# A two-layer encoder trunk: the recurrent mixer's order and ends, and a norm whose first squares are added on VectorE

**Trace summary.** How to read it: one execution, slowest core, us unless ns; L and a number is a source line. 1 busy time by engine, 2 the same in 40 slices (tenths; PEclk the granted TensorE clock), 3 DMA queues, 4 the chain that set the end, 5 groups by cost and what they waited for, 6 DMA issues and landing times.

```text
span 3717.2 us, 53190 instructions; the slowest of 8 cores (3709.9 to 3717.2 us)
## 1 busy us (share of the span) xinstructions
PE 3639.4 (98%) x18680; PEld 1739.2 (47%) x18680; DVE 1848.5 (50%) x3218; ACT 1244.9 (33%) x2207; POOL 251.8 (7%) x384
## 2 busy tenths in 40 slices
PE   7999999999999999999999999999999999999998
PEld 2444444444456544444444444444445554444443
DVE  4647623132677775232266575222257777623225
ACT  3325421111577543101143253111147755410103
POOL 0000000000033200000000000000003330000000
PEclk9999999999999999999999999999999999999999
DMA  6455124341112012211245111112111111112212
GB/s 149 71 111 137 35 47 101 57 102 35 35 24 47 24 35 65 61 34 35 43 117 132 38 44 37 35 35 46 35 35 24 31 39 35 35 35 39 41 34 91
DMA packets 74047, 204.94 MB, mean 55 GB/s; under 512 B 4288, under 2 KB 39232, under 8 KB 57664
## 3 DMA queue, kind: packets, MB, share of 16 engines
q0 software_dynamic: 34496, 142.62, 21.0%
q1 hardware_dynamic: 39296, 58.92, 4.8%
HBM read 292.75 MB, written 34.60 MB: 88 GB/s over the span
## 4 chain that ended last, share of the span: by engine, by line
PE 83%; DVE 7%; ACT 6%; issue 2%; DMA 1%; DVEq 0%; ACTq 0%; SPq 0%; POOLq 0%
PE ps L542 33%; PE ps L516 26%; PE ps L477 8%; PE ps L563 6%; PE ps L587 4%; PE ps L464 2%; DVE work L1074 2%; PE ps L491 1%; ACT work L864 1%; DVE hT_sb L942 1%; ACT L864 1%; ACT work L760 1%; DVE work L1089 1%; DVE work L1115 1%; ACT work L840 1%
## 5 line engine op out<-in xcount | busy, mean ns | idle before, releaser
L542 PE MATMUL ps<-hT_sb,slot 128*128 128x512 bf16 x5632 | 1219.2, 379 | 0.0
L516 PE MATMUL ps<-aT_sb,slot 128*128 128x512 bf16 x4864 | 1063.5, 379 | 6.3 <-DVE xT_sb L1009 4.3
L542 PEld LDWEIGHTS ps<-hT_sb,slot 128*128 128x128 bf16 x5632 | 551.1, 98 | 664.5
L516 PEld LDWEIGHTS ps<-aT_sb,slot 128*128 128x128 bf16 x4864 | 475.2, 98 | 578.6 <-issue 10.7
L1018 DVE TENSOR_TENSOR aT_sb<-ps,work 128x512 bf16<-128x512 f32 x352 | 243.0, 691 | 935.8 <-PE ps L542 934.4
L819 ACT ACTIVATE work<-ps 128x512 f32<-128x512 f32 x352 | 210.0, 597 | 1394.1 <-PE ps L542 1385.0
L1009 DVE TENSOR_TENSOR xT_sb<-ps,xT_sb 128x512 f32<-128x512 f32 x640 | 428.0, 687 | 418.5 <-PE ps L516 418.3
L587 PE MATMUL ps<-hT_sb,slot 128*128 128x512 bf16 x1536 | 351.4, 382 | 11.7 <-ACT work L850 8.5
L477 PE MATMUL ps<-hT_sb,slot 128*128 128x512 bf16 x1536 | 344.6, 383 | 7.3 <-DVE hT_sb L942 6.3
L760 ACT ACTIVATE work<-xT_sb 128x512 bf16<-128x512 f32 x432 | 246.4, 620 | 249.0 <-DVE xT_sb L1009 185.0
L942 DVE SCALAR_TENSOR_TENSOR hT_sb<-xT_sb,cst_sb,work 128x512 bf16<-128x512 f32 x368 | 250.0, 745 | 127.4 <-ACT work L771 127.4
(11 more groups left out here) (95 smaller groups left out, 2231.0 us busy)
## 6 DMA issues: line engine op xcount, KB each, us to landing
slot<-wp POOLq DMA_DIRECT2D x108, 1024.0 KB, 8.5
xT_sb<-xT SPq DMA_DIRECT2D x32, 512.0 KB, 9.6
slot<-hat POOLq DMA_DIRECT2D x16, 1024.0 KB, 5.2
outT<-xT_sb SPq DMA_DIRECT2D x32, 512.0 KB, 3.0
slot<-wp POOLq DMA_DIRECT2D x16, 768.0 KB, 8.9
hat<-work SPq DMA_DIRECT2D x32, 256.0 KB, 12.2
hat<-work SPq DMA_DIRECT2D x16, 512.0 KB, 9.1
work<-xT SPq DMA_DIRECT2D x2, 2048.0 KB, 12.3
```

Source lines behind the costliest of these rows:

```text
L516: mm = e.matmul(ps, lhsT=slot[:, kc, mo * 128:(mo + 1) * 128], rhs=aT[:, kc, tsl(tt)], start=(kc == 0), stop=(kc == nkc - 1))
L542: mm = e.matmul(ps, lhsT=slot[:, kc, co:co + 128], rhs=hT[:, kc, tsl(tt)], start=(kc == 0), stop=(kc == 7))
```

**Old kernel.**

| | before |
|---|---|
| time, median | 3718.84 us (lowest 3718.12 us) |
| profiled execution: its time, and the span of its slowest core | 3718.8 us, 3717.2 us |
| TensorE (PE) busy | 3639.4 us, 98% of the span |
| weight loads (PEld) busy | 1739.2 us, 47% |
| VectorE (DVE) busy | 1848.5 us, 50% |
| ScalarE (ACT) busy | 1244.9 us, 33% |
| GpSimd (POOL) busy | 251.8 us, 7% |
| chain that ended last, by engine | PE 83%, DVE 7%, ACT 6%, issue 2%, DMA 1% |
| DMA | 204.94 MB, mean 55 GB/s |

**Computes.**

```python
D_MODEL, BATCH, SEQ, DEPTH, D_FF, EPS = 1024, 16, 2048, 2, 2816, 1e-6

def rmsnorm(x, g):
    xf = x.astype(jnp.float32)
    y = xf * lax.rsqrt(jnp.mean(xf * xf, axis=-1, keepdims=True) + EPS)
    return (y * g.astype(jnp.float32)).astype(x.dtype)

def hgrn2_mixer(h, w_in, w_out, g_norm, lb):
    q, f, i, og = jnp.split(h @ w_in, 4, axis=-1)
    q = jax.nn.silu(q.astype(jnp.float32))
    g = lbf + (1.0 - lbf) * jax.nn.sigmoid(f.astype(jnp.float32))   # forget gate
    k = 1.0 - g
    logg = jnp.log(g)
    ...                                  # chunks: decayed state, attention inside the chunk
    o = rmsnorm(o, g_norm)               # per head
    return (o * jax.nn.silu(og)) @ w_out

def swiglu(h, w_in, w_out):
    a, b = jnp.split(h @ w_in, 2, axis=-1)
    return (jax.nn.silu(a) * b) @ w_out

def reference(x, mem, ...):
    for i in range(DEPTH):
        h = rmsnorm(x, norm_mix[i])
        x = x + (short_conv_mixer(h, ...) if i % 2 == 0 else hgrn2_mixer(h, ...))
        x = x + memory_cross_attn(rmsnorm(x, norm_xattn[i]), rmsnorm(mem, norm_mem[i]), ...)
        x = x + swiglu(rmsnorm(x, norm_ffn[i]), ffn_w_in[i], ffn_w_out[i])
    return rmsnorm(x, final_norm)
```

**Change tried.** There are five parts.

- Norm: for the four tiles ahead of each feed-forward and the first two tiles ahead of the recurrent mixer (`paired`), the first four squares are written in float32, added on VectorE by three additions (`norm_add`, the last one rounds to bfloat16), and TensorE adds five operands instead of eight.
- The mixer's loop: the first half of a unit's attention (`attend(j - 1, 0)`) moves behind the projection `project(j, 2, 0)`; ScalarE computes the small exponential `dco` behind the long one instead of ahead of it; a hyperbolic tangent of one column is computed into a new small buffer ahead of the wait for `d_k`; GpSimd also waits for `d_q`.
- The mixer's ends: the last unit's second attention half moves behind an output tile, the ring of banks starts anew and widens to eight banks earlier; at its head the last output tile of layer 0's feed-forward and the norm sum of the tile before the last are given fixed banks.
- The feed-forward runs in groups of 8, 6 and 8; the early squares of the next sequence's first norm are ordered with the sums.
- Some scratch buffers get other places.

```diff
-FFN_GROUPS = ((0, 8), (8, 8), (16, 6))
+FFN_GROUPS = ((0, 8), (8, 6), (14, 8))
+def paired(name, tt):
+    return name in ("ffn0", "ffn1") or name == "mix1" and tt < 2
...
             else:
                 squares(s, l, hook, tt, 0, 4)
+                if paired(hook, tt):
+                    add("nadd", s, l, (hook, tt))
             out(s, l, name, 1, nkc, tt)
             if early:
                 sums(s + 1, 0, "mix0", tt - 1)
-            squares(s, l, hook, tt, 0 if early else 4, 8)
+                squares(s, l, hook, tt, 0, 4)
+            squares(s, l, hook, tt, 4, 8)
...
-            for c in range(8):
-                pe.wait_ge("nrm_sq", (key, c))
-                e.matmul(ps, lhsT=onesb[:], rhs=nrm_q(key, c), start=(c == 0),
+            for c in (("sum", 4, 5, 6, 7) if nrm_paired(key) else range(8)):
+                if c == "sum":
+                    pe.wait_ge("nrm_add", (key, 3))
+                else:
+                    pe.wait_ge("nrm_sq", (key, c))
+                e.matmul(ps, lhsT=onesb[:], rhs=nrm_q(key, c), start=(c in ("sum", 0)),
                          stop=(c == 7)).then_inc(*inc("nrm_mm", (key, c)))
...
         def out_tile(slot, s, l, name, p, nkc, tt):
+            fixed = l == 0 and name == "ffn2" and tt == NT - 1
-                ps = take(("out",) + key, ("o_x", key))
+                ps = take(("out",) + key, ("o_x", key), 4 * p + mo if fixed else None)
...
                 if j >= 1:
                     turn_k(j - 1)
-                    attend(j - 1, 0)
                 project(j, 2, 0)
                 if j >= 1:
+                    attend(j - 1, 0)
                     attend(j - 1, 1)
                     outer(j - 1, 0)
...
             ring["banks"] = [0, 1, 2, 3]
+            ring["n"] = 0
...
             attend(n, 0)
+            out_tile(sl[1], s, 1, "hgrn", 1, 8, 0)
             attend(n, 1)
-            out_tile(sl[1], s, 1, "hgrn", 1, 8, 0)
...
             square_sums(n)
+            ring["banks"] = list(range(8))
...
-                norm_sums((s,) + info)
+                norm_sums((s,) + info, 7 if info == ("mix1", NT - 2) else None)
...
                 e.activation(out=h_E, in_=h_L, func=AF.Exp, scale=-1.0).then_inc(*inc("a_en", (s, n)))
-                e.activation(out=dco[:, 8 * (n % 2):8 * (n % 2) + 8], in_=dl[:], func=AF.Exp).then_inc(*inc("a_d", (s, n)))
                 act.wait_ge("a_en", (s, n))
                 e.activation(out=h_L, in_=h_L, func=AF.Exp).then_inc(*inc("a_eb", (s, n)))
+                e.activation(out=dco[:, 8 * (n % 2):8 * (n % 2) + 8], in_=dl[:], func=AF.Exp).then_inc(*inc("a_d", (s, n)))
...
                 act.wait_ge("h_f", (s, j))
+                e.activation(out=tiny[:, 0:1], in_=cc("gn", 0), func=AF.Tanh)
                 if j >= 1:
                     act.wait_ge("d_k", (s, j - 1))
...
+        def norm_add(key):
+            for i in range(1, 4):
+                dve.wait_ge("nrm_sq", (key, i))
+                if i > 1:
+                    dve.wait_ge("nrm_add", (key, i - 1))
+                e.tensor_tensor(out=nrm_q(key, "sum") if i == 3 else nrm_part(key, 0), in0=nrm_part(key, 0), in1=nrm_part(key, 1),
+                                op=ALU.add).then_inc(*inc("nrm_add", (key, i)))
...
                         pool.wait_ge("a_d", (s, n))
+                        pool.wait_ge("d_q", (s, n))
```

More of the change, by code:

```diff
@@ L328, in emit @@
     carry = sb("carry", [128, 4], F32)
+    tiny = sb("tiny", [128, 2], F32)
     dl = sb("dl", [128, 8], F32)
@@ L362, in nrm_q_at, with nrm_paired, nrm_part @@
             return 12 + c % 4
+        if nrm_paired(key):
+            lo = 21 if key[1] in ("ffn0", "ffn1") else 33.0625
+            return {"sum": 44.0625, 4: 45.0625, 5: lo + 1, 6: lo + 2, 7: lo}[c]
         return 40.0625 + c if c < 6 else (22 if key[1] in ("ffn0", "ffn1") else 34.0625) + c - 6
+    def nrm_paired(key):
+        return paired(key[1], key[2])
+    def nrm_part(key, i):
+        return wf(40.0625 + 2 * i, 512)
     def nrm_f(key):
@@ L369, in nrm_q @@
         return wb(nrm_q_at(key, c), 512)
-    MEMN_AT = (24, 0)
+    MEMN_AT = (24.0625, 0)
+    KVT_AT = (8.0625, 8)
+    STAGE_AT = (16.0625, 16)
     STAGES = (2, 4)
@@ L379, in memraw, with kvT @@
     def memraw(c):
-        return wf(8, 4096)[:, c * 512:(c + 1) * 512]
-    def kvT(d, m0, n):
-        return wb(8, 4096)[:, d * 512 + m0:d * 512 + m0 + n]
+        return wf(8.0625, 4096)[:, c * 512:(c + 1) * 512]
+    def kvT(l, d, m0, n):
+        return wb(KVT_AT[l], 4096)[:, d * 512 + m0:d * 512 + m0 + n]
     def stage(l, n):
-        return wb(16 + 4 * (n % STAGES[l]), 2048)
+        return wb(STAGE_AT[l] + 4 * (n % STAGES[l]), 2048)
     def hat_to(l, kv, n, h):
@@ L401, in xstage @@
         return wf(16 * tt, 4096)[:, c * 512:(c + 1) * 512]
-    vcar = [wf(4, 514), wf(32, 514)]
+    vcar = [W[:, 1024 + 514 * i:1024 + 514 * (i + 1)] for i in range(2)]
     silu_buf = [wf(32, 512), wf(34, 512)]
-    expP = [wb(24 + i, 512) for i in range(8)]
+    expP = [wb(25 + i, 512) for i in range(8)]
     hT_T = wf(0, 1024)
@@ L502, in fold @@
                     if kv == "k":
-                        mm = e.matmul(ps, lhsT=slot[:, 2 * h + dk, c * 128:(c + 1) * 128], rhs=kvT(2 * h + dk, 0, 512),
+                        mm = e.matmul(ps, lhsT=slot[:, 2 * h + dk, c * 128:(c + 1) * 128], rhs=kvT(l, 2 * h + dk, 0, 512),
                                       start=(dk == 0), stop=(dk == 1))
                     else:
-                        mm = e.matmul(ps, lhsT=kvT(2 * h + dk, c * 128, 128), rhs=slot[:, 2 * h + dk, :],
+                        mm = e.matmul(ps, lhsT=kvT(l, 2 * h + dk, c * 128, 128), rhs=slot[:, 2 * h + dk, :],
                                       start=(dk == 0), stop=(dk == 1))
@@ L704, in hgrn @@
             norm_sums((s, "xa1", 2))
-            ring["banks"] = list(range(8))
         pe.wait_ge("setup", 0)
@@ L749, in norm_ready, with claim @@
                 act.wait_ge("o_x", (s,) + stage_of + (c // 4, tt, c % 4))
+        def claim(at, freed):
+            if at in chain:
+                act.wait_ge(*chain[at])
+            chain[at] = freed
         def norm_squares(key, cs):
@@ L755, in norm_squares @@
                 norm_ready(key, c)
[L756 to L760, removed]
+                if nrm_paired(key) and c < 4:
+                    if c == 0:
+                        claim(44.0625, ("nrm_mm", (key, "sum")))
+                    for at in (0, 1):
+                        claim(40.0625 + 2 * (c > 0) + at, ("nrm_add", (key, max(c, 1) if c else 3)))
+                    dst = nrm_part(key, int(c > 0))
+                else:
+                    claim(nrm_q_at(key, c), ("nrm_mm", (key, c)))
+                    dst = nrm_q(key, c)
+                e.activation(out=dst, in_=norm_src(key, c), func=AF.Square).then_inc(*inc("nrm_sq", (key, c)))
         def norm_root(key):
@@ L798, in keys_values @@
                 act.wait_ge("pe_pkv", (l, kv, d))
-                e.activation(out=kvT(d, 0, 512), in_=bank(bank_of(("pkv", l, kv, d))), func=AF.Copy).then_inc(*inc("pkv0", (l, kv, d)))
+                e.activation(out=kvT(l, d, 0, 512), in_=bank(bank_of(("pkv", l, kv, d))), func=AF.Copy).then_inc(*inc("pkv0", (l, kv, d)))
         def fold(l, kv, cb):
@@ L990, in keys_values @@
                 dve.wait_ge("pe_pkv", (l, kv, d))
-                e.tensor_copy(out=kvT(d, 0, 512), in_=bank(bank_of(("pkv", l, kv, d)))).then_inc(*inc("pkv1", (l, kv, d)))
+                e.tensor_copy(out=kvT(l, d, 0, 512), in_=bank(bank_of(("pkv", l, kv, d)))).then_inc(*inc("pkv1", (l, kv, d)))
         def fold(l, kv, cb):
@@ L1226, in vector_program @@
                     tables()
+            elif kind == "nadd":
+                norm_add((s,) + info)
             elif kind == "lb":
@@ L1334, in sync_program @@
         for s in range(NSEQ):
-            e.dma_start(out=wf(8, 4096).rearrange("p (c m) -> p c m", c=8)[:, :, s * MEM:(s + 1) * MEM],
+            e.dma_start(out=wf(8.0625, 4096).rearrange("p (c m) -> p c m", c=8)[:, :, s * MEM:(s + 1) * MEM],
                         in_=md[s].rearrange("(c p) m -> p c m", p=128)).then_inc(*inc("mem", 0, 16))
```

**Outcome.** The kernel needs nearly the same time, 0.47% less.

The changed kernel takes 3702.26 us (median; lowest 3700.11 us) against 3720.83 us of the kernel before in the same comparison (lowest 3718.12 us): a ratio of 0.9953, with a 95% interval from 0.994 to 0.9966. It is about half a per cent faster, outside its uncertainty and far from 2%.

What follows compares the result with a forecast made beforehand. The prediction took TensorE, busy for 3639.4 of 3717.2 us, to bound nearly the whole kernel. From 3719 us it took 16 us for the norm, added 9 for the mixer's loop and took 6 for the ends: 3706 us, range 3690 to 3722.

Steps and rivals of the forecast that it cites:

- The norm: 60 matmuls at 0.26 us, 16 us.: In 20 tiles of norm, three matmuls each leave TensorE's stream, 60 in all at 0.26 us, about 16 us gained.
- The additions go to VectorE, which is half idle: In the norm, 60 additions move to VectorE; a tile's sums stand an output tile behind its squares, so most gain arrives.
- its way to the other side: Slower outcome, 3732 us: full 0.62 us lost in 30 mixer units, 19 us; VectorE delayed about 1 us in 16 closing tiles.
- The groups 8, 6, 8 leave the matmul count as it is.: In the feed-forward, the new group sizes keep the number of matmuls; no time was entered for them in the sum.
- The mixer's loop: 0.3 us over 30 units, 9 us lost.: In each mixer unit, 0.62 us of attention added, partly offset by an earlier table load: net about 0.3 us, 9 us lost.
- the early table load: In a mixer unit, ScalarE's table load can start only 0.33 us sooner, and the small tanh eats some of that.
- The ring: A mixer unit's chain: tanh frees a bank, third projection, ScalarE's wait of 3.63 us, logarithm, scan, exponentials, next tanh.
- The ends: the gap ahead of the mixer and its output tiles' waits for banks should mostly go, about 6 us.: At the mixer's ends, a 3.2 us gap ahead and 4.3 us of output tiles' bank waits mostly vanish, about 6 us gained.

**Why the prediction was right in its sum and wrong in its terms.**

The prediction was 3706 us, and 3702 us were measured, half a per cent below the kernel before. The main cause of the gain is that TensorE, busy for 98% of the span, got 60 norm matmuls fewer, and that the feed-forward's last group of eight blocks keeps VectorE from holding TensorE up: with eight sums put back the kernel took 3713.1 us, with the groups 8, 8, 6 put back 3723.4 us, against 3701.8 us with both. The mixer's edits lost time: with both the norm and the groups put back the kernel took 3726.4 us, about 7 us more than the kernel before.

- **The norm: 60 matmuls at 0.26 us, 16 us.** The mechanism was right and the size too large. The mean of 0.26 us is busy time, with the run-out of each sum's last matmul and short waits for late operands in it: a sum of eight is listed with 1.89 us, but the next matmul starts 1.72 us after it. In a row, 32 matmuls take 6.91 us, 0.216 us each, so 13 us were there to be had. Put back into the changed kernel, the sums of eight squares cost 11 us; with the groups 8, 8, 6 they cost only 3 us. The Trainium skill, "TensorE: Matmul & The Clock Gate", section "Wait — 56ns, not 53.3ns?", gives 215.7 ns from start to start for 512 columns at 2.4 GHz; this trace agrees with 216 ns.
- **The additions go to VectorE, which is half idle.** This was wrong for the output tiles ahead of the mixer, on which its norm is made. The 50% is a mean over all stages. With the paired norm alone, and six blocks in the last group, the way into the two mixers grew from 984.1 to 991.3 us: three additions that take turns with ScalarE held VectorE for 3.8 us a tile with 2.1 us of work, and TensorE stood for 2.5 us until VectorE freed a bank. The prediction had named this as its way to the other side, 1 us in each of 16 tiles; it was felt ahead of the two mixers alone, and with eight blocks in the last group it is nearly gone (982.5 us, against 984.6 us with sums of eight).
- **"The groups 8, 6, 8 leave the matmul count as it is."** This is the step that failed. The count is the same, and the prediction put the groups at nothing; putting 8, 8, 6 back into the changed kernel cost 21.6 us, and 13 us when the paired norm was out as well. What changed is which output tiles are long. The last group's output tiles are also where the next norm is made, with a fixed amount of norming and adding for VectorE a tile, 15.4 us at the handover to the second sequence; with six blocks TensorE's work there lasts 13.8 us and VectorE sets the pace, with eight it lasts 17.3 us. Without the paired norm that is worth 4.3 us at the handover and 3.4 us at the heads of the two mixers (from the first projection to the first value projection), where with six blocks a late addition to the trunk holds up a norm sum; smaller gains stand ahead of the second mixer and at the end.
- **The mixer's loop: 0.3 us over 30 units, 9 us lost.** The prediction saw a unit as a ring through the engines, which the first half of the attention lengthens and the early table load shortens. The ring was right, and its net size too: a steady unit grew from 17.80 to 18.15 us, 0.35 us, about 10 us in 30 units. Its parts were both smaller than forecast: moving the attention's first half back alone brought a unit to 17.68 us, so the attention costs 0.47 us and not 0.62, and the other edits give back 0.12 us and not 0.3. That one line of the change costs 14.7 us: without it the kernel took 3687.1 us.
- **The ends: the gap ahead of the mixer and its output tiles' waits for banks should mostly go, about 6 us.** Right in size behind the last unit and wrong at the head. From the last unit's value projection to the scores the two mixers got 4.9 us shorter, 155.2 to 150.3 us, and stay so with the norm and the groups put back. At the heads, the fixed banks gave nothing that a run shows: the heads got 3.0 us shorter, 27.7 to 24.7 us, but with the groups 8, 8, 6 put back they last 28.1 us. And the wait of 3.2 us at the second mixer's first projection came back at the output tile ahead of it, as 2.0 us with eight blocks in the last group and 3.7 us with six, both measured with the eight sums put back.

So the sum was near by luck: its errors cancelled. The norm gave 11 us and not 16. Loop and ends, forecast at 3 us lost, lost about 7 us. The groups, put at nothing, gave 13 us. Together that is 17 us, where 16.5 were measured on the span. That the two mixers take 722.1 us after and 722.4 us before hides this: the loop lost about 10 us in the steady units, the ends gave 4.9 and the groups 3.0 us, and 2.5 us are units of the kernel before that lasted longer than the steady ones, among them one more first unit at a reduced clock.

**What to carry to other kernels.**

Where one engine bounds the span, moving its work to an engine that is half idle on the mean pays only in stages where that engine has slack: compare both engines' time per tile in the very stage. Where a split of work leaves unequal groups, try the order in which the longest group meets the stage with the most side work; here it was worth 13 us. In a ring of engines, keep short work ahead of the link that the ring waits for, where it runs in the wait, and not behind it; here that was worth 14.7 us. And a stage whose time does not change can hide a loss and a gain: the two mixers kept their time within 0.3 us while their loop lost 10 us.

**What was not expected of the hardware.**

At the start of a mixer TensorE at times fell to half its clock. The timeline of the kernel before shows eight matmuls taking 3.48 us instead of 1.89 us:

```profile
2778.76 3.48 PE L587 MATMUL ps<-hT_sb,slot 128*128 128x512 bf16 x8 [0.44 <-ACT work L850]
```

The busy times by window show the granted clock in it, 0.50, the level of 1.2 GHz (after the window's length: PE, PEld, DVE, ACT and POOL busy us with counts, the clock, DMA share and GB/s):

```profile
2778.80:2782.00 3.20, 3.20 (x8) 1.09 (x9) 0.32 (x1) 0.73 (x1) 0.00 (x0) 0.50 0.00 0
```

Ahead of it TensorE had waited 0.64, 0.72 and 0.44 us between short transposes and attention products. With the attention's first half put back ahead of the third projection it waited 0.64, 0.73 and 0.30 us at that place in the first sequence; the granted clock from 990 to 1000 us was 1.00, and the first unit lasted 17.83 us. With GpSimd's added wait taken out as well the gaps were the same, 0.64, 0.73 and 0.30 us, but the clock over the same stretch was 0.83 on average and the first unit lasted 19.42 us. So gaps of this size may or may not cost the clock, at about 1.6 us a time, and a difference of that size between two kernels need not come from their edits. The same holds for longer waits: in one execution of the changed kernel two cores waited 2.28 and 2.27 us for a bank at the same output tile, and the 32 matmuls behind the wait took 8.76 us on the one, at a granted clock of 0.52 at first, and 7.07 us on the other, at 1.00.

The change of ScalarE's table costs 1.28 us in these traces, and the tanh starts 0.02 us behind it (1089.36 + 1.28 = 1090.64, tanh at 1090.66 us before). The Trainium skill, "ScalarE: Activation LUTs", section "What ACT_TABLE_LOAD costs", gives about 1283 ns for the load and 1380 ns of drain beside it, 2.66 us in all; the first figure agrees, and the drain is not seen here. Here the measurement decides.
